# The order of dense slices, transposes and values inside a unit of a sliding-window attention

**Profile.** How to read it: one execution, slowest core, us unless ns; L and a number is a source line. 1 busy time by engine, 2 the same in 40 slices (tenths; PEclk the granted TensorE clock), 3 DMA queues, 4 the chain that set the end, 5 groups by cost and what they waited for, 6 DMA issues and landing times.

```text
span 2212.4 us, 30673 instructions
## 1 busy us (share of the span) xinstructions
PE 2162.5 (98%) x12586; PEld 1756.0 (79%) x12586; DVE 1012.6 (46%) x1764; ACT 798.0 (36%) x1371; POOL 734.6 (33%) x339
## 2 busy tenths in 40 slices
PE   9999999999999999999999999999999999999999
PEld 8778888888888888888778888887886667877677
DVE  5665555531223233334356555444404673552672
ACT  6544333333232333333443333233314532333531
POOL 3116444455443333332154444442320101333102
PEclk9999999999999999999999999999999999999999
DMA  4113444432322222221024444422111000322002
GB/s 150 39 35 119 143 143 145 145 117 99 105 93 77 77 75 79 77 85 59 30 86 152 143 144 144 144 95 100 67 58 53 1 1 29 108 77 91 1 1 76
DMA packets 57659, 191.53 MB, mean 87 GB/s; under 512 B 8112, under 2 KB 11440, under 8 KB 57264
## 3 DMA queue, kind: packets, MB, share of 16 engines
q1 hardware_dynamic: 46128, 155.82, 21.2%
q10 hardware_dynamic: 11392, 33.75, 4.2%
HBM read 185.35 MB, written 2.10 MB: 85 GB/s over the span
## 4 chain that ended last, share of the span: by engine, by line
PE 85%; DVE 3%; ACT 2%; DVEq 1%; issue 1%; POOL 0%; POOLq 0%; DMA 0%
PE ps L173 21%; PE ps L175 20%; PE ps L174 20%; PE ps L2684 4%; PE ps L176 3%; PE ps L178 3%; PE ps L177 3%; PE ps L2716 2%; PE ps L2696 2%; PE ps L1120 2%; PE ps L1086 1%; PE ps L1102 1%; DVEq L1272 1%; PE ps L1141 0%; PE ps L2205 0%
## 5 line engine op out<-in xcount | busy, mean ns | idle before, releaser
L246 POOL TENSOR_TENSOR w_lo<-w_raw,w_hi 128x1024 fp32r<-128x1024 f32 x282 | 681.9, 2419 | 1371.0 <-ACT w_hi L163 1370.9
L163 ACT ACTIVATE w_hi<-w_raw 128x1024 fp32r<-128x1024 f32 x284 | 300.1, 1057 | 582.9 <-DMA w_raw<-in_wstream 582.7
L173 PE MATMUL ps<-h_hi,w_hi 128*128 128x512 f32 x1168 | 467.2, 400 | 3.4 <-DVE dvS L1156 1.8
L175 PE MATMUL ps<-h_hi,w_lo 128*128 128x512 f32 x1168 | 460.0, 394 | 0.0
L174 PE MATMUL ps<-h_lo,w_hi 128*128 128x512 f32 x1168 | 457.3, 392 | 0.0
L173 PEld LDWEIGHTS ps<-h_hi,w_hi 128*128 128x128 f32 x1168 | 220.1, 188 | 52.7 <-issue 3.8
L175 PEld LDWEIGHTS ps<-h_hi,w_lo 128*128 128x128 f32 x1168 | 220.0, 188 | 48.0
L174 PEld LDWEIGHTS ps<-h_lo,w_hi 128*128 128x128 f32 x1168 | 220.1, 188 | 47.2 <-issue 0.7
L176 PE MATMUL ps<-w_hi,h_hi 128*128 128x256 f32 x416 | 116.0, 279 | 0.0
L178 PE MATMUL ps<-w_hi,h_lo 128*128 128x256 f32 x416 | 114.9, 276 | 0.0
L177 PE MATMUL ps<-w_lo,h_hi 128*128 128x256 f32 x416 | 114.9, 276 | 0.0
(11 more groups left out here) (354 smaller groups left out, 4046.1 us busy)
## 6 DMA issues: line engine op xcount, KB each, us to landing
w_raw<-in_wstream SPq DMA_DIRECT2D x283, 512.0 KB, 3.3
f0mod_rows<-in_wmod ACTq DMA_DIRECT2D x24, 512.0 KB, 4.7
f1mod_rows<-in_wmod ACTq DMA_DIRECT2D x24, 512.0 KB, 4.5
dvS<-dvE SPq DMA_DIRECT2D x64, 32.0 KB, 1.9
out<-x SPq DMA_DIRECT2D x8, 256.0 KB, 3.2
x<-in_x SPq DMA_DIRECT2D x3, 512.0 KB, 6.5
l_dft<-in_dft ACTq DMA_DIRECT2D x4, 384.0 KB, 3.5
l_wuq<-in_wuq ACTq DMA_DIRECT2D x2, 768.0 KB, 6.2
```

The source lines that it names most:

```text
L163: self.A.activation(self.w_hi[:, n % RING, :], self.w_raw[:, n % RING, :], ACT.Copy).then_inc(self.w_high, 1)
L173: T.matmul(out, wh, ah, start=start, stop=False)
L175: return T.matmul(out, wl, ah, start=False, stop=stop)
L246: G.tensor_tensor(c.w_lo[:, n % RING, :], c.w_raw[:, n % RING, :], c.w_hi[:, n % RING, :].bitcast(F32), ALU.subtract).then_inc(c.w_low, 1)
```

**Starting point.**

| what | before |
|---|---|
| time, median of 3 runs | 2214.13 us |
| the profiled execution: its own time / its span | 2213.76 us / 2212.4 us |
| mean granted TensorE clock | 0.994 |
| TensorE busy over the span | 2162.5 us (98%) |
| VectorE / ScalarE / GpSimd busy | 1012.6 / 798.0 / 734.6 us |
| TensorE busy from 36.5 to 158 us | 119.9 of 121.5 us |
| VectorE / ScalarE busy from 36.5 to 158 us | 77.3 / 61.2 us |

**Computes.**

```python
def window_gqa_sink(h, w_qkv, w_out, sink):
    qkv = h @ w_qkv
    q = qkv[..., :1024].reshape(b, s, 4, 4, 64)            # 16 heads of 64
    k = qkv[..., 1024:1280].reshape(b, s, 4, 64)
    v = qkv[..., 1280:].reshape(b, s, 4, 64)
    o, lse = banded_attention(q, k, v, slopes, 1, 128, 128)  # |s - t| <= 128, ALiBi bias
    o = o * jax.nn.sigmoid(lse - sink)[..., None]
    return o.reshape(b, s, 1024) @ w_out
```

**Modification.** In every unit all slices go behind the scores, the transposes and the values, in one portion, where there were two portions. The number of slices per unit goes from 2.5 (units 0 to 15, then 2) to 2.67 (units 0 to 14, then 2), so that the 64 slices end at unit 26 and not at unit 27. The pieces of the output projection that fill the last units begin at unit 27, one in each, where unit 28 had two. Two slices, and not one, stand ahead of the first scores.

```diff
-    DONE = [min(64, (5 * (u + 1) + 1) // 2 if u < 16 else 40 + 2 * (u - 15)) for u in range(UNITS)]
+    DONE = [min(64, (8 * (u + 1) + 2) // 3 if u < 15 else 40 + 2 * (u - 14)) for u in range(UNITS)]
...
             goal = self.DONE[u] if u < self.UNITS else 64
-            half = (done + goal) // 2
             if u == 0:
-                self.slices(0, half)
+                self.slices(0, 2)
+                done = 2
             if u < self.UNITS:
                 self.scores(u)
             if u % 4 == 1 and u > 4:
                 self.spread_out_of(u // 4 - 1)
-            if u:
-                self.slices(done, half)
             if 1 <= u <= self.UNITS:
                 self.turn_probs(u - 1)
-            self.slices(half, goal)
-            if u == 28:
+            if 2 <= u <= self.UNITS:
+                self.sum_values(u - 2)
+            self.slices(done, goal)
+            if u == 27:
                 T.wait_ge(self.evacuated, 10)
                 T.wait_ge(self.spread_out, 6)
-            if u >= 28:
-                out.pieces(2 if u == 28 else 1)
-            if u >= 2:
+            if u >= 27:
+                out.pieces(1)
+            if u > self.UNITS:
                 self.sum_values(u - 2)
             done = goal
```

**Forecast.** The prediction took TensorE to bound the stage; 4.2 us and 1.0 us of added passing, less 0.9 us of vanished waits, with small changes elsewhere, came to about +4.1 us, 2218.2 us, range 2213.0 to 2222.0 us.

**Outcome.** The edit hardly moved the run time (+0.24%).

| what | before | after |
|---|---|---|
| time, median of 10 runs each | 2213.93 us | 2219.57 us |
| ratio of the two, 95% interval | | 1.0024 [1.0014, 1.0034] |
| the profiled execution: its own time / its span | 2213.76 / 2212.4 us | 2218.01 / 2216.7 us |
| first scores to the first slice behind the last values | 33.44 to 158.13: 124.69 us | 33.57 to 163.52: 129.95 us |

A forecast was written before the change was run, and what follows sets the result against it.

The forecast's parts named there:

- The passing between kinds of matmul: First layer's sliding attention, TensorE: 0.46 us a unit instead of 0.29, adding 4.2 us over 25 units and 1.0 in five last.
- transposes straight into values: Inside each unit: transposes that go directly into values cost 0.19 us, a price read from the dilated attention.
- The idea that this price belongs to the other attention alone: Strongest way to no slowdown: 0.19 us is particular to the dilated attention, units cost the same, time about 2213 us.
- The four waits of 0.22 us at tile starts: TensorE at tile starts: chunks end a unit before their tile needs them, so these waits go, saving 0.9 us.
- the start: Start of the sliding attention stage: expected to change by some tenths.
- The wait of 0.87 us for ScalarE's copy: TensorE waiting for ScalarE's copy of the spread reciprocals: expected to stay or grow a little.
- no new wait in most units: Scores to transposes stays over 3 us, against some 2 us for bias, maximum and exponentials, so no new wait expected.
- the outcome with the chance of 0.44: Whole kernel: slower by over 0.2%, chance 0.44.
- within 0.2% (0.48): Whole kernel: time within 0.2% of before, chance 0.48.

**Why the prediction was right, and where it was off.**

The main cause of the measured 5.6 us is that the slices now part the values from the next scores, which is one more change of matmul shape in each of some thirty units. It costs about 0.15 us in a full unit: 3.7 us over 25 units, and a little over 1 us in the last ones. TensorE's matmuls have three shapes here: the full array of 128*128 (slices and transposes), 64*128 (scores) and 128*64 (values). Between slices and transposes, both on the full array, little is lost. Six transposes behind a slice take 0.57 us, 0.06 less than 0.105 us each would make; a slice between two groups of transposes takes 0.78 us, 0.09 more than in steady flow, and the two nearly cancel. The second is seen in the kernel before, in a unit that spreads reciprocals:

```profile
101.24 0.48 PE L173 MATMUL ps<-h_hi,w_hi 128*128 128x512 f32 x1
...
102.02 0.60 PE L730 MATMUL ps<-ident,wprob 128*128 128x128 f32 x4
```

In the order of before (scores, slices, transposes, slices, values) the shape changes three times a unit: scores to slices, slices to values, values to the next scores. In the new order (scores, transposes, values, slices) it changes four times, because the values no longer lie against the next scores. What the timeline shows agrees: 0.29 us of passing a unit before, 0.45 after. The slices between values and scores take 0.21 us over steady flow, while values take 0.59 us for eight and 0.81 for twelve whether slices or scores come next. That transposes run straight into values is not what costs: it is 0.17 to 0.18 us, and slices put between the two cost 0.19.

The runs bear this out in two pairs that differ only in the place of the values. With the one portion of slices put between transposes and values, the shape changes three times again, and the kernel took 2213.14 us, level with the kernel before; that is 5.8 us less than the changed one, each taken against the runs of before beside it, and its stage took 124.16 us instead of 129.95. With two portions and the values directly behind the transposes it changes four times, and the kernel took 2222.43 us, 6.0 more than two portions with the values last (2216.39 us). How many portions there are matters less, 0.04 or 0.05 us a unit (0.29 against 0.25 us, and 0.50 against 0.45); whether the values touch the next scores matters. In all these orders the fourth change is this same parting of values and scores, so no run tells the count of changes apart from the price of that one place. The Trainium skill ("TensorEngine Tiling (Array Packing)", Key Properties) says that changing the tiling mode, and not just the tile, drains TensorE. This trace agrees: about 0.1 us, up to 0.2 us between transposes and values, at the changes of shape, and nearly nothing in sum between slices and transposes. That a drain is what passes in those 0.1 us is the page's word; no run here looks inside.

Point by point:

- The passing between kinds of matmul, forecast at 4.2 us in 25 units and 1.0 us in the last ones, measured 3.7 and about 1.05. Its largest term, transposes straight into values, was taken from another attention of the same kernel (0.19 us) and came out at 0.17 to 0.18. The idea that this price belongs to the other attention alone, which would have meant no slowdown, fell.
- The four waits of 0.22 us at tile starts did go, as forecast, and the start, left open at "some tenths", gave back 0.45 us.
- The wait of 0.87 us for ScalarE's copy stayed, at 0.97 us.
- What the sum lacked is a term for new waits: the prediction expected "no new wait in most units" and looked only at bias, maximum and exponentials. Those gave 0.24 us in one late unit, but three waits of 0.6 us for the reciprocals came, 1.8 us in all. Finishing blocks one unit earlier in every tile, which took away the waits at tile starts, put GpSimd's subtraction of 2.40 us on top of VectorE's small addition in front of the reciprocals, which then took 2.11 us instead of 0.16. With the spread of the reciprocals moved behind the values these waits were gone and the kernel took 2216.30 us, some 2.7 less.
- So the forecast of +4.1 us was short of the measured +5.6 mostly by these 1.8 us, and the time lay inside the range. The measured slowdown of 0.24% was the outcome with the chance of 0.44; the one held a little likelier, within 0.2% (0.48), did not come.

The profiled span rose by 4.3 us only, where the stage rose by 5.4. The missing microsecond lies near 1125 us: in both kernels TensorE stands there for almost 5 us (4.86 and 4.71) for weights, and runs at 1.2 GHz for a while afterwards (granted clock 0.82 and 0.84 in the stretches of about 15 us behind it); five slices then took 6.11 us in the profiled execution of before and 5.69 in that of after, and the next ones 0.70 against 0.69 us each. That this is chance between executions is argued and not shown; the medians of ten runs differ by 5.6 us, near the 5.4 us of the stage.

**What to carry to other kernels.**

When a TensorE-bound loop mixes full-array matmuls with ones of half the rows or half the columns, count the changes of shape in one turn of the loop and price each from distances between starts in the trace; the number of portions counted for less here, and the orders that put full next to full and the two half shapes next to each other were the cheap ones. Before moving work that is done in blocks, see whether the new rhythm makes another engine's long operation fall on the same short step of every turn. A wait that a reordering leaves in place can grow in the new order (from 0.87 to 1.99 us here), and the clock behind it can fall, as it did in one profiled execution.

**What the runs showed of the hardware.**

- A wait of 2.0 us of TensorE with two portions and the values last was followed by a stretch with a granted clock of 0.66, most of it at 1.2 GHz, which cost another 1.5 us. The same wait of 2.0 us in the kernel with two portions and the values early, and one of 1.6 us with the portion in between, were followed by 1.00. Far behind the stage, where the two kernels do the same work, it was the other way round: a wait of 1.79 us was followed by 1.2 GHz with the values early (granted clock 0.50 from 1741 to 1744 us), and by 1.00 with the values last and in the kernel before. So the wait alone does not decide it; what else does stays open here.
- A VectorE addition of eight columns, 0.16 us by itself, took 2.11 us three times, each time until GpSimd's operation on 128x1024 numbers ended.
